# Cap on chunks under way only for the short convolution and second output projection; x's place becomes four ring slots

### What is the reference?

```python
def attn_pool_mixer(x, w_in, w_pool, b_pool, pool_scale, w_out):       # layer 0
    h = x @ w_in                                                       # 1024 x 2048
    q, k, v, u = jnp.split(h, [ATT_WIDTH, 2 * ATT_WIDTH, 3 * ATT_WIDTH], axis=-1)
    a = moba_attention(q, k, v)                                        # 8 heads of 64
    p = multiscale_pool(u, w_pool, b_pool, pool_scale)
    return jnp.concatenate([a, p], axis=-1) @ w_out                    # 1024 x 1024

def short_conv_mixer(x, w_in, conv_w, conv_b, w_out):                  # layer 1
    b_gate, c_gate, hval = jnp.split(x @ w_in, 3, axis=-1)             # 1024 x 3072
    return (b_gate * causal_dwconv(c_gate * hval, conv_w, conv_b)) @ w_out

def conv_glu_ffn(x, w_up, conv_w, conv_b, w_down):                     # both layers
    g, u = jnp.split(causal_dwconv(x @ w_up, conv_w, conv_b), 2, axis=-1)
    return (jax.nn.silu(g) * u) @ w_down                               # 1024 x 5632, 2816 x 1024

# every layer: x = LN(alpha * x + mixer(x)); x = LN(alpha * x + ffn(x))
```

### What was edited?

The four slots that lay at the end of `raw_late` move to `xt`, and are given once the keys are made and x_lo is ready. What `xt` held later goes to a new tile, `work`, of the same size. The limit of four chunks under way holds for the loads of ch, b and out1 alone.

```diff
-EARLY, LATE = 19, 16
+EARLY, MIDDLE, LATE = 19, 4, 12
...
-FREE = FIRST["up0"] + 16
+
+CAPPED = range(FIRST["ch"], FIRST["up1"])
...
-    ends = [c for c in loads if PLAN[c] in "kqvu"] + [-2] + [c for c in ORDER if PLAN[c] not in "kqvu"]
+    ends = [c for c in loads if PLAN[c] == "k"] + ["keys"] + [c for c in loads if PLAN[c] in "qvu"] + ["values"]
+    ends += [c for c in ORDER if PLAN[c] not in "kqvu"]
...
-        given += [(EARLY + s, FIRST["out0"] - 1) for s in range(LATE)] if end == -2 else [(slot[end], end)]
+        if end == "keys":
+            given += [(EARLY + s, 2 * len(PIECES) - 1) for s in range(MIDDLE)]
+        elif end == "values":
+            given += [(EARLY + MIDDLE + s, FIRST["out0"] - 1) for s in range(LATE)]
+        else:
+            given += [(slot[end], end)]
...
+        work = sb("work", [P, DC, SEQ])
+        raw_middle = xt[:, :, :].rearrange("p k n -> p (k n)").rearrange("p (a n) -> p a n", n=WIDE)
...
-        x_flat = xt[:, 5:7, :].rearrange("p k n -> p (k n)")
+        x_flat = work[:, 5:7, :].rearrange("p k n -> p (k n)")
...
-                if ISSUE[c] >= FREE:
+                if ISSUE[c] in CAPPED:
...
                     sp.wait_ge(chunk_done, DONE[by])
+                    if by == 2 * len(PIECES) - 1 and SLOT[c] >= EARLY:
+                        sp.wait_ge(x_lo_ready, len(PIECES))
```

More of the change, by code:

```diff
@@ L162, in trunk_program @@
         raw_late = sb("raw_late", [P, LATE, WIDE])
+        work = sb("work", [P, DC, SEQ])
+        raw_middle = xt[:, :, :].rearrange("p k n -> p (k n)").rearrange("p (a n) -> p a n", n=WIDE)
         def slot(c):
             s = SLOT[c]
-            return raw[:, s, :] if s < EARLY else raw_late[:, s - EARLY, :]
-        x_flat = xt[:, 5:7, :].rearrange("p k n -> p (k n)")
+            if s < EARLY:
+                return raw[:, s, :]
+            return raw_middle[:, s - EARLY, :] if s < EARLY + MIDDLE else raw_late[:, s - EARLY - MIDDLE, :]
+        x_flat = work[:, 5:7, :].rearrange("p k n -> p (k n)")
         x = x_flat[:, 0:DC * T].rearrange("p (k n) -> p k n", n=T)
@@ L176, in trunk_program @@
         keys = probs[:, 0, :]
-        sums_sb, sums_halo_sb, pair = xt[:, 0:2, :], xt[:, 2, :], xt[:, 3, 0:HALF]
-        z_sum, sq_sum = xt[:, 4, 0:T], xt[:, 4, T:2 * T]
+        sums_sb, sums_halo_sb, pair = work[:, 0:2, :], work[:, 2, :], work[:, 3, 0:HALF]
+        z_sum, sq_sum = work[:, 4, 0:T], work[:, 4, T:2 * T]
         kt_flat = kt[:, :, :].rearrange("p a n -> p (a n)")
@@ L204, in trunk_program @@
         of_lazy = small[:, 40:40 + 8 * LAZY].rearrange("p (b i a) -> p b i a", b=LAZY, a=2)
-        loaded = [sem(f"loaded{i}") for i in range(EARLY + LATE)]
+        loaded = [sem(f"loaded{i}") for i in range(EARLY + MIDDLE + LATE)]
         x_loaded = [sem(f"x_loaded{i}") for i in range(len(PIECES))]
```

### Where does the old version spend its time?

One profiled execution on the slowest core, in us unless ns is written; L12 is line 12 of the kernel. 1 busy time (PEld: TensorE's weight loads), 2 busy tenths in 40 slices (PEclk: granted clock), 3 DMA queues, 4 the chain that ended last, 5 costly groups with the idle time before them and its releaser, 6 DMA issues.

```text
span 341.9 us, 11872 instructions; the slowest of 8 cores (330.7 to 341.9 us)
## 1 busy us (share of the span) xinstructions
PE 270.1 (79%) x5372; PEld 219.2 (64%) x5372; DVE 131.9 (39%) x424; ACT 72.7 (21%) x184; POOL 3.6 (1%) x15
## 2 busy tenths in 40 slices
PE   4999799987867979999978678469568597676951
PEld 2688587787767757564977578468568386444541
DVE  0671838610556622332415831014763132222033
ACT  3611523420104412311200021000133111112001
POOL 1000000000000000000000000000000000000000
PEclk9999899998998999999989989989989899988995
DMA  7999999949999999999999999999999899999921
GB/s 201 316 324 341 329 321 312 341 124 286 311 331 314 327 332 314 339 313 334 305 326 319 331 310 328 299 329 317 328 315 315 280 329 322 317 317 289 405 81 31
DMA packets 29618, 102.58 MB, mean 300 GB/s; under 512 B 4352, under 2 KB 4480, under 8 KB 29568
## 3 DMA queue, kind: packets, MB, share of 16 engines
q1 hardware_dynamic: 29568, 101.82, 91.8%
HBM read 101.55 MB, written 0.26 MB: 298 GB/s over the span
## 4 chain that ended last, share of the span: by engine, by line
PE 57%; issue 37%; DVE 2%; DMA 1%; ACT 1%; POOLq 0%; POOL 0%; SPq 0%; ACTq 0%
PE ps L750 32%; PE ps L769 7%; PE ps L910 4%; PE ps L832 2%; PE ps L916 2%; PE ps L834 2%; PE ps L833 2%; DMA raw<-stream 1%; PE ps L804 1%; PE ps L815 1%; PE ps L869 1%; DVE xt L641 1%; DVE kt L634 0%; DVE kt L637 0%; PE ps L949 0%
## 5 line engine op out<-in xcount | busy, mean ns | idle before, releaser
L750 PEld LDWEIGHTS ps<-xt,raw 128*64 128x64 f32 x1472 | 49.8, 145 | 17.4 <-issue 14.6
L750 PE MATMUL ps<-xt,raw 128*64 128x66 f32 (+2 forms) x1472 | 52.0, 232 | 11.2 <-issue 9.5
L750 PE MATMUL ps<-xt,raw_late 128*64 128x66 f32 (+2 forms) x1344 | 46.7, 230 | 16.3 <-issue 16.0
L750 PEld LDWEIGHTS ps<-xt,raw_late 128*64 128x64 f32 x1344 | 44.5, 143 | 22.0 <-issue 20.9
L679 DVE SCALAR_TENSOR_TENSOR v<-ps,table,v 128x68 f32<-128x68 f32 (+1 forms) x72 | 15.6, 280 | 81.2 <-ACT v L449 81.2
L449 ACT ACTIVATE v<-ps,table 128x68 f32<-128x68 f32 (+1 forms) x72 | 23.3, 405 | 87.2 <-PE ps L750 82.9
L750 PE MATMUL ps<-pt,raw 128*64 128x72 f32 (+2 forms) x768 | 28.2, 231 | 9.0 <-issue 8.9
L750 PEld LDWEIGHTS ps<-pt,raw 128*64 128x64 f32 x768 | 26.3, 142 | 10.2 <-issue 9.9
L910 PE MATMUL ps<-raw_late,h 128*64 128x512 f32 x80 | 21.4, 658 | 2.5 <-DMA raw_late<-stream 2.5
L750 PE MATMUL ps<-h,raw 128*64 128x70 f32 (+2 forms) x416 | 17.6, 256 | 4.6 <-issue 4.6
L750 PE MATMUL ps<-h,raw_late 128*64 128x66 f32 (+2 forms) x480 | 16.0, 223 | 5.8 <-issue 5.8
(11 more groups left out here) (122 smaller groups left out, 281.5 us busy)
## 6 DMA issues: line engine op xcount, KB each, us to landing
raw<-stream SPq DMA_DIRECT2D x110, 512.0 KB, 7.0
raw_late<-stream SPq DMA_DIRECT2D x77, 512.0 KB, 6.6
xt<-stream SPq DMA_DIRECT2D x3, 512.0 KB, 9.0
xt<-stream SPq DMA_DIRECT2D x2, 256.0 KB, 4.0
raw<-stream SPq DMA_DIRECT2D x2, 256.0 KB, 4.7
own<-own_in SPq DMA_DIRECT2D x1, 344.0 KB, 12.4
wpool<-wpool_in SPq DMA_DIRECT2D x1, 256.0 KB, 18.0
out<-xt SPq DMA_DIRECT2D x2, 128.0 KB, 2.1
```

The costliest lines, as they stand in the source:

```text
L750: made = pe.matmul(dst[half:half + HALF, j * step:j * step + n], slot(c)[:, at + j * P + half:at + j * P + half + HALF], moving, start=fir ...
```

### What were the times without the change?

| | kernel before |
|---|---|
| time, median of 3 runs | 352.92 us (351.12 to 352.93) |
| the profiled execution's own time | 344.06 us |
| its span, slowest core (2) | 341.9 us |
| spans of the 8 cores | 330.7 to 341.9 us |
| PE busy | 270.1 us (79%) |
| PEld busy | 219.2 us (64%) |
| DVE / ACT busy | 131.9 us (39%) / 72.7 us (21%) |
| HBM read | 101.55 MB, 298 GB/s over the span |
| queue of the loads (q1) | 91.8% of 16 engines' span |
| chain that ended last | PE 57%, issue 37%, DVE 2% |

### What happened to the run time?

The kernel now needs 1.8% more time.

| | before | after |
|---|---|---|
| time, median | 352.16 us (350.24 to 354.44, 10 runs) | 357.91 us (353.46 to 359.31, 9 runs) |
| ratio to before | 1 | 1.0176, 95% interval 1.0138 to 1.0215 |
| the profiled execution's own time | 344.06 us | 359.31 us |
| its span, slowest core | 341.9 us (core 2) | 357.1 us (core 4) |

The change makes the kernel slower by 1.8%; 348.5 us was predicted. A kernel's executions fall into a faster and a slower state, and the ratio and its interval are of the faster ones, so it is not quite the 1.016 of the two medians. The two profiled executions differ by more than the medians do, and partly for reasons beside the change: the one of before took 344.06 us, 6 us less than the fastest of its ten runs in the table, and its mean granted clock is 0.94, where that of after is 0.86. So the 5.7 us of the medians count and not the 15 us of the spans.

The account below looks back on a forecast made before the run. The prediction took the stream of weights to bound the kernel: 352.9 us, minus 4.7 for the closed hole, plus about 0.3 for restarts and the extra wait, gave 348.5 us, range 344.5 to 353.5 us.

Parts of the forecast that it names:

- The stream of weights bounds this kernel.: Whole kernel: weight loads set the time, as DMA share is 0.97 to 1.00 in every long stretch after 10 us.
- 37% of "issue": The profile page's chain: 37% is "issue", read as time in which TensorE mostly waits for chunks.
- Lifting the cap costs no throughput.: Feed-forward blocks: 318 GB/s capped against 324 uncapped; lifting the cap is worth 0 to 2%, mostly left out.
- The hole at 68 to 78 us: Stream rests there, share 0.53; four slots given at about 45 us should close it, saving about 4.7 us.
- little gives this back: After the hole: DMA and TensorE start 4 to 5 us ahead and mostly keep that, the stream staying near 1.00.
- The way to the other side that was named: Both feed-forwards, uncapped: leading cores take bandwidth from lagging ones, some 5 us, time about 354 us; chance of slower 0.14.

Follow-up runs that it names:

- the second run of the whole change: The whole change (four slots moved, cap only for ch, b and out1) timed again beside the kernel before: 348.85 us against 343.14 us, ratio 1.0179.

### Why was the prediction wrong?

- **Main cause.** Lifting the cap of four chunks under way from the feed-forwards makes the kernel slower: with that part alone it took 348.84 us against 344.18 us (ratio 1.0144). TensorE's instructions come by DMA as well, 256 in a packet of 16 KB, beside the weights. With 11 to 13 chunks under way instead of 4, TensorE stood still at those fetches for 39.7 us, against 28.9 us in the kernel with the four slots moved and the cap kept, at nearly the same clock and busy time (275.2 and 276.2 us). With most loads cut to an eighth of their columns it stood still at them for only 5.8 us.
- **"The stream of weights bounds this kernel."** Only just true of the kernel before, and only at its end. Its 37% of "issue" was put down to missing chunks; the trace says otherwise, as from the first feed-forward up to that of layer 1 every chunk had landed at least 6.8 us before TensorE was done with it, and over the whole kernel 37.2 us were stalls at fetches against 7.5 us of waits for chunks. The bound was a narrow balance: TensorE was done with the last chunk 1.7 us after it had landed. Lengthen its stalls, and it becomes the bound: 11.2 us after the last landing with the cap alone lifted, 16.2 us with the whole change. This reading is the first step that failed.
- **"Lifting the cap costs no throughput."** Right for the stream (318 and 322 GB/s in stretches where it had 318 and 331), but throughput was not what the cap protected. The step that made the sum wrong is that this term was set to nothing: lifting the cap costs 1.4% (4.7 us) by itself, and 2.6% on top of the slots (1.0179 for the whole change over 0.9919 for the slots alone, measured on different chips).
- **The hole at 68 to 78 us is closed by four slots in x's place.** Right. With the slots alone the stream's share there is 0.94 to 1.00 on all cores, where it was 0.53 on the slowest, and the kernel took 340.78 us against 344.18 us. The size was 4.7 us in the forecast and is 3.4 us (1.4 to 4.2 us by the interval). The loads into x's place went out at 34 to 40 us and not at about 45 us, which does the forecast no harm.
- **The slots' gain lasts to the end ("little gives this back").** Wrong with the cap lifted. A stream that is ahead helps only while TensorE waits for it, and after the change it waits 0.1 us for chunks: with slots and cap together the ratio was 1.018 in both comparisons, no better than the 1.0144 of the cap alone.
- **The way to the other side that was named**, leading cores taking bandwidth from lagging ones, gave a time (354 us) in the right direction by a mechanism that the traces do not show: the cores' last chunks land between 322.2 and 327.2 us, closer together than before (317.7 to 328.8 us), and TensorE waits for chunks for 0.1 us in all. That the sign came out as there is luck. The range ended at 353.5 us and missed the 357.9 us.
- **What stays open.** Eight chunks under way from the feed-forward of layer 0 to the end were slower (ratio 1.0308) than the 11 to 13 that the ring's free slots allow in the feed-forwards, with four in between (1.0144). While the loads of the feed-forwards are under way, the two kernels take about the same time between the same fetches (70.2 and 70.0 us for layer 0, 105.1 and 106.5 us for layer 1); while those of the short convolution and the output projection are, it was 63.4 us with eight and 59.3 us with four. So the cost is there at eight already, and no growth from 8 to 12 is seen. Between 4 and 8 nothing was measured. By which queueing a fetch is delayed is not seen: its packet itself takes 1.1 us on average in every kernel, so what grows lies ahead of the packet's start.

### What carries over to other kernels?

"Issue" waits of TensorE that come every 256 instructions are stalls at the fetch of its own instructions; look for the packets of the instruction queue beside them before they are taken for waits for data. A long stream of loads with a cap on what is under way can be worth more than one without. In this kernel the best was the fewest that hold the DMA share near 1.00 (four of 512 KB; with three the share fell to 0.89 and the time rose by 10.5%); in another, try it. Before a stream is moved earlier, check how long after the last landing the busiest engine is done: with 1.7 us, either may be the bound after the next change.

### What did the runs show of the hardware?

- The fetches are on queue 8, 42 packets of 16,384 bytes in TensorE's 10,744 instructions. The Trainium skill's page "Runtime: NRT & Kernel Launch", section "Instruction fetch mechanics", says that the instruction memory is refilled in blocks of 16 KiB, 256 instructions each, and that crossing one is mostly hidden. The trace agrees on the block. It does not on the cost: in the kernel before 17 fetches a core stop TensorE, for 2.2 us each.
- With more loads under way than four, a fetch costs more. At a granted clock of 1.0, the whole change's profiled execution lost 1.3 us a fetch with 1 to 4 chunks under way (54 fetches) and 2.4 us with 12 or more (79 fetches). With the cap alone lifted it was 1.3 and 1.7 us, in the second run of the whole change 1.3 and 1.5 us. These fetches lie in different stages of the kernel; taken at the same ones, the 24th to the 38th of the 42, while the loads of layer 1's feed-forward are under way, and at a clock of 1.0, a fetch cost 1.8 us in the kernel before and 1.7 us with the slots alone (four under way), 2.4 us with the cap alone, 2.3 us with eight under way, and 2.1 and 2.0 us in the two executions of the whole change. The sign is the same each time, the size is not. The Trainium skill's page "DMA: Bandwidth & Descriptors", section "Queues, rings and completion order", says that each DMA engine goes round robin between its queues, packet by packet. By that rule alone a deeper queue of loads would delay a fetch no further, and the lifted cap would cost nothing; the runs differ.
- A fetch costs less at a lower clock: in the kernel with the slots alone, one met at a granted clock of 1.0 cost 1.2 us (140 fetches), one met at 0.81 cost 0.8 us (132 fetches). Among the 24th to the 38th fetches alone it was 1.7 and 0.8 us. On its cores 4 and 5, at a mean clock of 0.84 and 0.85, the stalls at fetches were 24.8 and 18.4 us in all, on cores 0 and 1, at 0.94 and 0.955, they were 35.3 and 37.4 us. All its cores ended within 5.5 us of each other.
- The granted clock also falls to half, 1.2 GHz, for 3 us and more at a time. Up to the last chunk these stretches were 32.7 us a core in the kernel before, 23.9 us with the slots alone and 25.6 us with the cap alone, so they are not what the lifted cap costs. With most loads cut to an eighth of their columns, where TensorE hardly stands still, they were 6.8 us.
